# Two stage boundaries of a two-layer hybrid-mixer backbone: an early first feed-forward unit, and summed squares at the start

## The edit

`first_modulation`: VectorE adds up the eight squares, and TensorE sums the total once, in place of eight times. The modulation rows come first, each chunk is turned behind the rows of the next, and the sum stands before the last turn. ScalarE copies rows out between the squares. Of the first four weight items only the first is split here; the other three are split in `project`, behind the first piece of h.

`mix_out` and `hidden`: the two halves (gate, up) of the first unit's weights are loaded in the last block of `mix_out`, into the places of the first two `w_out` chunks once their last use is over, and split in its last two steps. In the first block of a layer, `hidden` computes this unit ahead of its loop, and the loop of loads starts with unit 1.

```diff
+        WF_EARLY = [WO[half] for half in range(2)]
...
@@ sync: mix_out
+                made, last_block = before(l, 0, 0, 0, 0)[1], len(mix_steps(l)) - KD
+                for half in range(2):
+                    sp.wait_ge(sem("yb_made"), made + last_block + half + 3)
+                    sp.dma_start(region(WF_EARLY[half][1], KD * P), t["ffn_in"][l, 0, half]).then_inc(sem(f"wf_in{half}"), 16)
                 handover("sp", sp)
@@ sync: hidden
-                for u in range(2):
+                for u in range(int(block == blocks(l)[0]), 2):
...
@@ tensor: first_modulation
                 turn_rope()
-                sum_x(RENEWALS[0])
                 pe.wait_ge(sem("sil_ready"), 1)
                 pe.wait_ge(sem("rope_kept"), 5)
-                for c in range(ADA_FIRST // ADA_M):
-                    pe.wait_ge(sem(f"slot_in{c}"), 16)
-                    modulation_rows(bank(c), region(ADA0_AT + c * ADA_M * D, KD, BANK)).then_inc(sem("ada0_made"), 1)
-                pe.wait_ge(sem("ada0_kept"), ADA_FIRST // ADA_M)
                 pe.wait_ge(sem("sel_ready"), 1)
-                modulation_turn(bank(4), ADA_ROWS0, ADA_FIRST).then_inc(sem("ada0_turned"), 1)
+                rows(0)
+                for c in range(1, chunks):
+                    rows(c)
+                    turn_chunk(c - 1)
+                r = RENEWALS[0]
+                pe.wait_ge(sem("x0_added"), 1)
+                for c in range(0, r.n, BANK):
+                    w = min(BANK, r.n - c)
+                    last = mm(r.x_root()[:, c:c + w], ones[:], r.y(0)[:, c:c + w], start=True, stop=True)
+                last.then_inc(sem("x_summed"), 1)
+                turn_chunk(chunks - 1)
                 handover("pe", pe)
@@ tensor: hidden
+                if block == blocks(l)[0]:
+                    for half in range(2):
+                        w = [region_r(at, KD, P) for at in WF_EARLY[half]]
+                        pe.wait_ge(sem(f"wf_ready{half}"), index * KH + 2)
+                        pe.wait_ge(sem("up_done" if half else "silu_done"), index * KH + 1)
+                        for k in range(KD):
+                            last = mm3(bank(half, n), [x[:, k, :] for x in w], [x[:, k, t0:t0 + n] for x in h],
+                                       start=(k == 0), stop=(k == KD - 1))
+                        last.then_inc(sem("up_made" if half else "gate_made"), 1)
+                    done = 1
@@ scalar: first_modulation
                 for k in range(KD):
                     square(RENEWALS[0], k)
+                    if k in (3, 5):
+                        keep_rows((k - 3) // 2)
+                for c in range(2, ADA_FIRST // ADA_M):
+                    keep_rows(c)
                 root(RENEWALS[0].x_root(), "x_summed", 0, "x_root")
...
-                for i in range(GROUP):
-                    item_hi(0, i)
+                item_hi(0, 0)
                 handover("act", act)
@@ scalar: project, after the first round_h of layer 0
+                    for i in range(1, GROUP):
+                        item_hi(l, i)
@@ scalar: mix_out, last in each step i
+                    if i >= len(steps) - 2:
+                        early_hi(l, i - len(steps) + 2)
@@ scalar: hidden
-                if block == blocks(l)[0]:
-                    half_hi(l, block, FIRST, 0)
-                half_hi(l, block, FIRST, 1)
+                if block != blocks(l)[0]:
+                    half_hi(l, block, FIRST, 1)
@@ vector: first_modulation
+                r = RENEWALS[0]
+                dve.wait_ge(sem("sq_ready"), 1)
+                for k in range(1, KD):
+                    dve.wait_ge(sem("sq_ready"), k + 1)
+                    v.tensor_tensor(r.y(0), r.y(0), r.y(k), ALU.add)
+                    if k < KD - 1:
+                        dve.drain()
+                dve.drain().then_inc(sem("x0_added"), 1)
                 scan_constants()
-                for i in range(GROUP):
-                    item_lo(0, i)
-                dve.wait_ge(sem("ada0_turned"), 1)
+                dve.wait_ge(sem("ada0_turned"), ADA_FIRST // ADA_M)
                 keep_modulation(bank(4, 2 * ADA_FIRST), 0, ADA_FIRST)
                 dve.drain()
                 with_gain(0, 1, 0)
+                item_lo(0, 0)
                 handover("dve", dve)
@@ vector: project
                     for p in range(len(r.pieces)):
                         norm_h(r, p)
+                        if p == 0:
+                            for i in range(1, GROUP):
+                                item_lo(l, i)
@@ vector: mix_out, last in each step i
+                    if i >= len(steps) - 2:
+                        early_lo(l, i - len(steps) + 2)
@@ vector: hidden
-                if block == blocks(l)[0]:
-                    half_lo(block, FIRST, 0)
-                half_lo(block, FIRST, 1)
+                if block != blocks(l)[0]:
+                    half_lo(block, FIRST, 1)
```

More of the change, by code:

```diff
@@ L1134, in first_modulation, with rows, turn_chunk @@
             def first_modulation():
+                chunks = ADA_FIRST // ADA_M
+                def rows(c):
+                    pe.wait_ge(sem(f"slot_in{c}"), 16)
+                    modulation_rows(bank(c), region(ADA0_AT + c * ADA_M * D, KD, BANK)).then_inc(sem("ada0_made"), 1)
+                def turn_chunk(c):
+                    pe.wait_ge(sem("ada0_kept"), c + 1)
+                    modulation_turn(bank(4)[:, 2 * ADA_M * c:2 * ADA_M * (c + 1)], ADA_ROWS0[:, c * BANK:(c + 1) * BANK], ADA_M
+                                    ).then_inc(sem("ada0_turned"), 1)
                 turn_rope()
-                sum_x(RENEWALS[0])
                 pe.wait_ge(sem("sil_ready"), 1)
                 pe.wait_ge(sem("rope_kept"), 5)
-                for c in range(ADA_FIRST // ADA_M):
-                    pe.wait_ge(sem(f"slot_in{c}"), 16)
-                    modulation_rows(bank(c), region(ADA0_AT + c * ADA_M * D, KD, BANK)).then_inc(sem("ada0_made"), 1)
-                pe.wait_ge(sem("ada0_kept"), ADA_FIRST // ADA_M)
                 pe.wait_ge(sem("sel_ready"), 1)
-                modulation_turn(bank(4), ADA_ROWS0, ADA_FIRST).then_inc(sem("ada0_turned"), 1)
+                rows(0)
[9 more added lines that the diff above has]
+                turn_chunk(chunks - 1)
                 handover("pe", pe)
@@ L1566, in first_modulation, with keep_rows @@
                                    ).then_inc(sem("rope_kept"), 1)
[L1567 to L1570, removed]
+                def keep_rows(c):
                     act.wait_ge(sem("ada0_made"), c + 1)
@@ L1573, in first_modulation @@
                                    ).then_inc(sem("ada0_kept"), 1)
-                for i in range(GROUP):
-                    item_hi(0, i)
+                for k in range(KD):
+                    square(RENEWALS[0], k)
+                    if k in (3, 5):
+                        keep_rows((k - 3) // 2)
+                for c in range(2, ADA_FIRST // ADA_M):
+                    keep_rows(c)
+                root(RENEWALS[0].x_root(), "x_summed", 0, "x_root")
+                item_hi(0, 0)
                 handover("act", act)
@@ L1906, in half_hi, with early_hi @@
                                ).then_inc(sem(f"wf_hi{half}"), 1)
+            def early_hi(l, half):
+                act.wait_ge(sem(f"wf_in{half}"), 16 * (blocks(l)[0][0] * KH + 1))
+                nc.scalar.copy(region_r(WF_EARLY[half][0], KD * P), region(WF_EARLY[half][1], KD * P)
+                               ).then_inc(sem(f"wf_hi{half}"), 1)
             def renew_at(w, u):
@@ L2476, in unit_lo, with early_lo @@
                      ).then_inc(sem("wb_ready"), 1)
+            def early_lo(l, half):
+                dve.wait_ge(sem(f"wf_hi{half}"), blocks(l)[0][0] * KH + 1)
+                hi, lo = WF_EARLY[half]
+                rest(region_r(lo, KD * P), region(lo, KD * P), region_r(hi, KD * P)).then_inc(sem(f"wf_ready{half}"), 1)
             def half_lo(block, u, half):
```

## The program it belongs to

```python
for l in range(DEPTH):                       # DEPTH = 2
    hl = modulate(rms_norm(xl, g[0]), mod_l[0], mod_l[1])
    hc = modulate(rms_norm(xc, g[0]), mod_c[0], mod_c[1])
    mc, ml = hybrid_mixer(hc, hl, ...)       # one projection in, four head groups, one projection out (w_out)
    xl = xl + mod_l[2] * rms_norm(ml, g[1])
    hl = modulate(rms_norm(xl, g[2]), mod_l[3], mod_l[4])
    xl = xl + mod_l[5] * rms_norm(swiglu(hl, ffn_w_in[l], ffn_w_out[l]), g[3])
    ...                                      # in layer 0 the same for xc
def swiglu(h, w_in, w_out):
    gate, up = jnp.split(h @ w_in, 2, axis=-1)   # hidden width 2816, 22 units of 128
    return (jax.nn.silu(gate) * up) @ w_out
```

## Where the time went without the edit

| what | value |
| --- | --- |
| time, median of 3 | 3639.35 us (3635.96 to 3640.7) |
| profiled execution, its own time | 3638.04 us |
| its span | 3636.2 us |
| TensorE (PE) busy | 3441.6 us, 95% |
| VectorE (DVE) busy | 1611.9 us, 44% |
| ScalarE (ACT) busy | 1449.9 us, 40% |
| PE busy, 40 slices in tenths | 6999997999999999999999999988998999999997 |
| granted PE clock, same slices | 8999976999999999999999999978999999999998 |
| PE waits that a split (DVE, line 2097) ended, before line 1102 | 30.9 us in 9 waits |

### Profiler output for the unedited kernel

One profiled execution on the slowest core, in us unless ns is written; L12 is line 12 of the kernel. 1 busy time (PEld: TensorE's weight loads), 2 busy tenths in 40 slices (PEclk: granted clock), 3 DMA queues, 4 the chain that ended last, 5 costly groups with the idle time before them and its releaser, 6 DMA issues.

```text
span 3636.2 us, 60333 instructions
## 1 busy us (share of the span) xinstructions
PE 3441.6 (95%) x23140; PEld 2918.5 (80%) x23140; DVE 1611.9 (44%) x2435; ACT 1449.9 (40%) x2388; POOL 532.7 (15%) x709
## 2 busy tenths in 40 slices
PE   6999997999999999999999999988998999999997
PEld 5878985677788888999999877976777788888886
DVE  4223224888434532643542322326886354324332
ACT  4223123778434432533532323135775343223322
POOL 0142032233101100100100142021332110000000
PEclk8999976999999999999999999978999999999998
DMA  6235653010213323433443434451111232233223
GB/s 231 54 121 171 176 137 92 29 34 25 79 66 132 110 93 127 144 132 118 155 134 113 116 101 149 142 141 54 34 30 52 104 116 98 93 111 131 93 96 106
DMA packets 277629, 385.68 MB, mean 106 GB/s; under 512 B 56800, under 2 KB 216992, under 8 KB 276064
## 3 DMA queue, kind: packets, MB, share of 16 engines
q1 hardware_dynamic: 259664, 321.45, 28.9%
q0 software_dynamic: 17808, 62.08, 4.6%
HBM read 326.90 MB, written 56.56 MB: 105 GB/s over the span
## 4 chain that ended last, share of the span: by engine, by line
PE 66%; PEld 17%; issue 8%; DVE 3%; ACT 3%; DMA 2%; DVEq 1%; ACTq 0%; PEldq 0%; SPq 0%; POOL 0%
PE psum L1102 15%; PE psum L1103 15%; PE psum L1104 15%; PEld psum L1104 6%; PEld psum L1102 6%; PEld psum L1103 6%; PE psum L1388 5%; PE psum L1423 4%; PE psum L1407 2%; PE psum L1115 1%; ACT region L1843 1%; PE psum L1349 1%; PE psum L1190 1%; PE psum L1152 1%; PE psum L1336 1%
## 5 line engine op out<-in xcount | busy, mean ns | idle before, releaser
L1102 PE MATMUL psum<-part,part 128*128 128x512 f32 (+2 forms) x4304 | 1532.4, 356 | 39.1 <-DVE part L2097 30.9
L1103 PE MATMUL psum<-part,part 128*128 128x512 f32 (+2 forms) x4304 | 1507.1, 350 | 0.0
L1104 PE MATMUL psum<-part,part 128*128 128x512 f32 (+2 forms) x4304 | 1506.9, 350 | 0.0
L2097 DVE TENSOR_TENSOR part<-region,part 128x1024 fp32r<-128x1024 f32 (+4 forms) x460 | 553.6, 1204 | 1153.4 <-ACT part L1905 528.4
L1102 PEld LDWEIGHTS psum<-part,part 128*128 128x128 f32 x4304 | 814.8, 189 | 147.4 <-issue 55.3
L1103 PEld LDWEIGHTS psum<-part,part 128*128 128x128 f32 x4304 | 815.2, 189 | 83.0 <-issue 4.8
L1104 PEld LDWEIGHTS psum<-part,part 128*128 128x128 f32 x4304 | 814.7, 189 | 77.7
L1905 ACT CAST part<-region 128x1024 fp32r<-128x1024 f32 x220 | 231.1, 1050 | 464.5 <-PE psum L1104 452.9
L1843 ACT ACTIVATE region<-psum,region 128x1280 f32<-128x1280 f32 (+1 forms) x216 | 266.7, 1235 | 52.2 <-DVE region L2412 39.3
L1896 ACT CAST part<-region 128x1408 fp32r<-128x1408 f32 x80 | 109.8, 1373 | 346.3 <-DMA region<-in_ffn_out 185.1
L2755 POOL DMA_DIRECT2D region<-xdram x28 | 20.4, 732 | 1347.9 <-PE psum L1158 968.8
(11 more groups left out here) (203 smaller groups left out, 2920.8 us busy)
## 6 DMA issues: line engine op xcount, KB each, us to landing
region<-in_ffn_in SPq DMA_DIRECT2D x220, 512.0 KB, 3.4
region<-in_ffn_out SPq DMA_DIRECT2D x80, 704.0 KB, 4.0
region<-in_ada_w SPq DMA_DIRECT2D x80, 512.0 KB, 4.5
proj<-region SPq DMA_DIRECT2D x96, 128.0 KB, 4.2
region<-xdram POOLq DMA_DIRECT2D x20, 512.0 KB, 6.1
region<-in_ada_w SPq DMA_DIRECT2D x4, 2048.0 KB, 23.3
region<-in_w_out SPq DMA_DIRECT2D x16, 512.0 KB, 3.5
xdram<-region POOLq DMA_DIRECT2D x32, 256.0 KB, 2.5
```

The costliest lines, as they stand in the source:

```text
L1102: mm(out, a[0], b[0], start=start, stop=False)
L1103: mm(out, a[0], b[1], start=False, stop=False)
L1104: return mm(out, a[1], b[0], start=False, stop=stop)
L2097: return v.tensor_tensor(lo, x, hi.bitcast(F32), ALU.subtract)
```

## A guess before measuring

TensorE, busy 95% of the span, was taken to bound the kernel. Feed-forward starts 15.5 us (8.5 layer 0, 7 layer 1) plus start 9.5 us sum to 25 us, giving 3614 us, range 3606 to 3625.

## On the chip

The kernel now needs 0.57% less time.

The changed kernel takes 3618.67 us, median of 5 runs (3615.4 to 3619.76), against 3639.35 us: the ratio is 0.9943, 95% interval 0.9932 to 0.9954. That is 20.7 us or 0.57% less. The profiled execution took 3618.67 us, its span is 3616.9 us.

What follows compares the result with a forecast made beforehand.

Steps and rivals of the forecast that it cites:

- the clock's part of the gain in layer 1: Gate half of layer 1's first feed-forward unit: matmuls return to full clock once the idle stretch goes, worth 2.8 us.
- The start: Before the first projection matmul: one eighth of the sums remains, matmul at 56 us instead of 66.4, gaining 9.5 us.
- transfers take over as the limit once the sum is short: At the start: DMA is saturated until about 40 us, so the last chunk lands at 37 to 39 us.
- the later pieces of h would keep their lead: In the projection: three moved splits delay later pieces of h by 4 to 5 us, which their lead should just cover.
- Layer 0's first unit: Layer 0's feed-forward start: 6.20 us stand falls to tenths, gate half from 8.2 us towards 5.4; gain 8.5 us.
- Layer 1's first unit: Layer 1's feed-forward start: the 6.15 us stand nearly goes, less a later sum; gain 7 us.
- The delay of the sum by the two early splits on VectorE: Before layer 1's feed-forward: two splits of 1.24 us in VectorE's dense last steps push the sum by some 1.5 us.
- The strongest way to the other side: Late h pieces stall TensorE at block boundaries and the clock stays low, ending near 3641 us; held unlikely, slower 0.02.

## Review

### Why the prediction came out as it did

The forecast was 3614 us (3606 to 3625), 25 us faster. Measured were 3618.67 us, 20.7 us faster. The direction and the mechanism were right. Of the missing 4.3 us, 1.7 us lie in one term, the clock's part of the gain in layer 1; most of the rest went in stages whose code is the same in both kernels, and its cause is shown only in part.

The main cause, shown: three stretches in which TensorE did work that could be taken from it, or stood, became shorter. With only the start changed the kernel was 8.3 us faster (4.7 to 11.3), with only the feed-forward starts changed 14.6 us (10.2 to 20.4), and with both 20.7 us (16.7 to 24.7), in a second measurement 19.0 us (12.7 to 22.6). In the first profile of the changed kernel its lead, the time by which it is ahead of the kernel before at the same instruction, grows by 9.37 us over the start, 8.34 us over layer 0's first feed-forward unit and 5.29 us over layer 1's. That is 23.0 us together, of which 19.5 us are left at the end.

- The start: forecast 9.5 us; the lead at the end of the projection is 9.4 us in the mean of four profiles with the new start (8.7 to 10.8). The reason given, that transfers take over as the limit once the sum is short, holds: TensorE waits for the last weight chunk until 38.02 us, forecast 37 to 39. What made most of the gain is the sum taken off TensorE's line: with the eight-part sum put back ahead of the rows the first projection matmul came 6.9 us later. The three splits moved behind the first piece of h carry some 3 us more: put back they cost 3.5 us at that matmul and 3.0 us at the end of the projection. That the later pieces of h would keep their lead in spite of the moved splits was right; no new wait appears in the projection. The forecast had no term for the clock here: the first projection matmul, forecast at 56 us, came at 57.15 us with the last chunk's rows at a granted clock of 0.53 (3.60 us), and at 55.47 us in the second profile, where they ran at 1.00 (1.92 us). The forecast lies between the two, so its agreement with the mean is in part luck.
- Layer 0's first unit: forecast 8.5 us, measured 8.34 us. TensorE's stand between its last sum and the first hidden matmul went from 6.20 to 0.26 us, and the gate half, from its first matmul to the cast behind its last, from 8.18 to 5.78 us: the granted clock at its start was 0.50 before and 1.00 after.
- Layer 1's first unit: forecast 7 us, measured 5.3 us. This is the term that was mis-sized. The forecast took the clock's part of the gain, which it put at 2.8 us and which was 2.4 us in layer 0, for granted in layer 1 too. There the gate half still took 7.34 us against 7.57, with the granted clock at 0.50 for its first matmuls, so the clock gave back only 0.2 us. The delay of the sum by the two early splits on VectorE had been foreseen, at 1.5 us; it was 0.83 us. Stand 5.9 us, less 0.83, plus 0.2, is 5.3. In the one profile with the same code there in which the clock stayed up, the gate half took 5.80 us and the lead grew by 6.8 us, near the 7 us forecast.
- Whether the clock falls at that place differs from one execution to the next: in four of five profiles with this code it fell behind a stand of 2.3 us, in one it did not. With the splits made earlier on VectorE the stand was 1.60 us and the clock stayed up, in one profile. That a shorter stand is the remedy is thus likely and not shown.
- What was given back between the three places, 3.5 us in the first profile, went in stages that have the same code in both kernels. The scan of layer 0 took 102.4 us before, 103.5 us after, 98.1 us with only the feed-forward starts changed and 107.4 us with the early splits moved, though nothing in it or ahead of it differs between the changed kernel and the one with the early splits moved. So it varies by some microseconds by itself. But with the new start it took 103.1 to 107.4 us in four profiles and with the old one 98.1 and 102.4 us; that the new start lengthens it somewhat is not excluded. What in the scan varies was not tried. One stretch, from layer 0's first unit to the end of that layer, was 1.4 to 3.6 us longer in all seven later profiles than in the single one of the kernel before, also where only the start had been changed. In four of the seven a fall of the clock that the profile before does not have is worth 1.4 to 1.6 us of it; for the rest, whether that one profile was short by chance stays open.
- The strongest way to the other side, late pieces of h and a clock that stays low after the shorter gaps too, was held unlikely. Late pieces of h did not appear; the low clock came true in layer 1 and not in layer 0.

### What to carry to other kernels

A load and split that stand behind a barrier are worth their full wait, 5.9 us each here, if buffers whose last use is over can take them earlier; place them where the engine that splits is idle, not in its densest steps. When many partial sums go to TensorE only to be added, adding on an idle engine first and reducing once takes them off the line; then look for the next limit, here a transfer. Count the clock's refund behind a shortened gap as a range and not as a fixed term: behind stands of 2.3 to 2.4 us the granted clock here fell in some executions and stayed up in others.

### What the runs showed of the hardware

The clock behind the same stand of 2.3 us before layer 1's sum came out either way: in the profile after the change the granted clock is 0.50 (1.2 GHz) from 2871.2 to 2873.5 us and the gate half takes 7.34 us; with three weight splits put back at the start, far ahead of this place, it is 1.00 (2.4 GHz) and the gate half takes 5.80 us. What TensorE did there was the same: matmuls without a break for over 30 us, the stand, a sum of 1.12 us and a stand of 0.26 us. The Trainium skill, page "TensorE: Matmul & The Clock Gate", Part 1, says that the monitor behind the gate is free-running, and that the point at which the clock rises therefore depends on where the first matmul lands. Here it is a fall that comes or stays away; the two profiles are in keeping with such a monitor and do not show it.

In the second profile of the changed kernel the clock fell earlier, during the sum, which took 2.03 us instead of 1.12, and the first matmuls of the gate were slow for a shorter time (columns: stretch, its length, busy us and instructions of PE, weight loads, DVE, ACT, POOL, then the granted PE clock, DMA share, GB/s):

```profile
2866.00:2868.70 2.70, 2.03 (x2) 0.46 (x2) 0.41 (x1) 0.85 (x2) 0.00 (x0) 0.60 0.00 0
2868.70:2871.00 2.30, 2.24 (x7) 1.89 (x8) 0.00 (x0) 0.08 (x1) 2.15 (x3) 0.73 0.61 203
2871.00:2874.00 3.00, 3.00 (x14) 2.44 (x13) 0.00 (x0) 0.00 (x0) 0.74 (x2) 1.00 1.01 370
```

The lead gained there is the same 5.3 us, so the half clock cost as much, only at another place.

A stretch of layer 0's later feed-forward, whose code is the same in all kernels, shows the same. In all eight profiles TensorE stands 2.37 to 2.42 us there for a split. The granted clock over the stretch is 1.00 in four of them, which take 47.3 to 47.7 us for it, and 0.96 or 0.97 in the other four, which take 48.7 to 48.9 us. In the kernel before, and with only the feed-forward starts changed:

```profile
1456.20:1503.48 47.28, 43.47 (x245) 42.05 (x244) 32.47 (x45) 21.63 (x31) 14.80 (x15) 1.00 0.47 156
...
1444.71:1493.40 48.69, 45.01 (x246) 43.81 (x245) 33.51 (x45) 21.29 (x31) 14.75 (x15) 0.96 0.44 152
```
